# Value-type projections in units of 256 rows by 512 columns, one token tile per PSUM bank, with x loaded in two halves of tokens

### Which function is being tuned?

```python
z = x @ w_in                      # x: tokens x 1024
cuts = [W_A, 2 * W_A, 3 * W_A, 4 * W_A, 4 * W_A + 2 * H_A, ...]
qa, ka, va, oa, gates, qb, kb, vb = jnp.split(z, cuts, axis=-1)
logi = gates[..., :H_A]
logf = jax.nn.log_sigmoid(gates[..., H_A:])
# ka, va: keys and values of the mLSTM, 512 columns each ("mk", "mv")
# vb: values of three dilated attentions, 512 columns each ("v0", "v1", "v2")
# sqk = einsum(q, k) * weights(cumsum(logf), logi); state = sum of w * k * v
```

### What does the change do?

A value-type unit now covers 256 rows and all 512 columns, and a matmul is 512 columns wide. `mk`, `mv` and `v2` have eight token tiles and go through their weights in two runs of four tiles, so that their weights are loaded and converted twice (eight units each, not four); `v1` and `v0` stay at four. x is loaded and split in two halves of tokens, the second half while the first run of `mk` is computed. The warm-up shrinks, the far tiles get four buffers of half the depth, and the stages around `v0` move.

```diff
-WARM = 37
+WARM = 13
-        for half in range(2):
-            u += [(m, half, 0), (m, half, 1)]
-            u += [("mq", half + 2 * (m == "mv"), 0)]
+        for run in range(2):
+            u += [(m, run, p) for p in range(4)]
+            u += [("mq", run + 2 * (m == "mv"), 0)]
...
+    for j in range(4):
+        u += [("q2", j, 0)] + [("v2", j // 2, 2 * (j % 2) + p) for p in range(2)]
+    for j in range(4):
+        u += [("q1", j, 0), ("v1", 0, j)]
+    u += [("q0", 0, 0), ("v0", 0, 0), ("q0", 1, 0), ("v0", 0, 1), ("q0", 2, 0), ("q0", 3, 0), ("v0", 0, 2), ("v0", 0, 3)]
...
 AFTER = {
-    ("mk", 0, 1): ["gate"], ("mq", 0, 0): ["rows1"], ("mk", 1, 0): ["rows2"], ("mk", 1, 1): ["s_mk", "rows3"],
-    ("mv", 0, 1): ["cols"], ("mq", 2, 0): ["kt"], ("mv", 1, 1): ["s_mv"], ("mq", 3, 0): ["hist", ("head", 0)],
+    ("mk", 0, 3): ["gate"], ("mq", 0, 0): ["rows1"], ("mk", 1, 1): ["rows2"], ("mk", 1, 3): ["s_mk", "rows3"],
+    ("mv", 0, 3): ["cols"], ("mq", 2, 0): ["kt"], ("mv", 1, 3): ["s_mv"], ("mq", 3, 0): ["hist", ("head", 0)],
...
-    return {"v0": range(5, 7), "v1": range(3, 6)}.get(kind, range(3, 7))
+    return {"v0": range(4, 7), "v1": range(1, 7)}.get(kind, range(3, 7))
...
-            [("x_far", 16064, [P, 2, 2, SEQ], F32R)],
+            [("x_far", 16064, [P, 4, 2, SEQ // 2], F32R)],
```

On SyncE, and on TensorE in the gate product and in a value-type unit:

```diff
+                for i in range(2):
+                    sp.dma_start(raw[0][:, 512 * i:512 * i + 512], a["w"][0, :, 512 * i:512 * i + 512]).then_inc(first_in[i], 16)
+                    load_x(0, (i,))
+                load(1)
+                load_x(0, range(2, KT))
+                load(2)
+                load_x(1, range(0, 4))
+                load(3)
+                load_x(1, range(4, KT))
...
                     pe.wait_ge(gate_in, 16)
+                    pe.wait_ge(xlo, ALL_SPLIT)
...
-                            out = bank(banks[i // 2], i % 2 * 256, i % 2 * 256 + 256, slice(0, xh.shape[-1]))
-                            pe.matmul(out, xh, wh[:, k, :], start=kt == 0 and i % 2 == 0, stop=False, skip_group_check=True)
-                            pe.matmul(out, xh, wl[:, k, :], start=False, stop=False, skip_group_check=True)
-                            ins = pe.matmul(out, xl, wh[:, k, :], start=False, stop=kt == KT - 1, skip_group_check=True)
+                            pe.matmul(bank(b), xh, wh[:, k, :], start=kt == 0, stop=False)
+                            pe.matmul(bank(b), xh, wl[:, k, :], start=False, stop=False)
+                            ins = pe.matmul(bank(b), xl, wh[:, k, :], start=False, stop=kt == KT - 1)
```

On ScalarE (VectorE makes the low parts in the same order):

```diff
+                def split_x(i, ks):
+
+                    lo, hi = HALVES[i]
+                    for k in ks:
+                        act.wait_ge(*((x_late[k // 2], 16 * 2) if i else (x_in[k], 16)))
+                        act.copy(x_hi[:, k, lo:hi], x_raw[:, k, lo:hi]).then_inc(xhi, 1)
+
+                for i in range(2):
+                    first_unit(i)
+                    split_x(0, (i,))
+                convert(-1, CONVERT[-1][1:])
+                split_x(0, range(2, KT))
+                act.copy(xs2[:, :, 0:TD], x_raw[:, :, S0:S0 + TD]).then_inc(xhi, 1)
                 act.wait_ge(consts_in, 16 * 2)
...
                             v_out(kind, half, banks[:-2])
                             if s not in OUT_WEIGHTS.values():
                                 convert(s)
-                            gather_far(NEXT_HALF.get(UNITS[s], ()))
+                            if (kind, half) == ("mk", 0):
+                                split_x(1, (2 * p, 2 * p + 1))
...
-                pool.wait_ge(x_in[HALVED - 1], 16)
+                pool.wait_ge(x_in[4], 16)
                 pool.dma_start(ident[:, :], a["c_ident"]).then_inc(consts_in, 16)
                 pool.dma_start(vecs[:, :], a["vecs"]).then_inc(consts_in, 16)
```

More of the change, by code:

```diff
@@ L594, in program @@
             sem(n) for n in ("consts_in", "mask_in", "mconsts_in", "att_in", "vc_in", "res_in", "win_in"))
-        x_in = [sem(f"x_in{k}") for k in range(KT)]
+        x_in, x_late = [sem(f"x_in{k}") for k in range(KT)], [sem(f"x_late{k}") for k in range(KT // 2)]
         gate_in, first_hi, first_lo = sem("gate_in"), sem("first_hi"), sem("first_lo")
         first_in = [sem(f"first_in{i}") for i in range(2)]
-        half_in, half_hi, half_lo = ([sem(f"half_{n}{i}") for i in range(HALVED)] for n in ("in", "hi", "lo"))
         raw_in = [sem(f"raw_in{i}") for i in range(RAW0 + RAW_EXT)]
@@ L627, in program @@
         for kind, j, p in UNITS:
-            quiet = (kind.startswith("dn") and p < 3) or (kind in V_KINDS and not (j == 1 and p == 1))
+            quiet = (kind.startswith("dn") or kind in V_KINDS) and p < 3 and (kind, j) != ("v2", 0)
             parts_before.append(parts_before[-1] + quiet)
@@ L635, in used_up @@
                 return part_done, parts_before[u + 1]
+            if (kind, j) == ("v2", 0) and p < 3:
+                return far_used, 2 * p + 2
             if kind in V_KINDS:
-                return ps.full((kind, "samples"))
+                return ps.full((kind, "samples") if j == RUNS[kind] - 1 else (kind, j, v_banks(kind)[-1]))
             return ps.full((kind, j, len(chunks(kind)) - 1))
@@ L723, in far_step, with far_steps @@
         def far_step(u, k):
-            return 4 * (2 * UNITS[u][1] + UNITS[u][2]) + k
-        def far_steps(u):
-            n = far_step(u, 4)
+            return KT * UNITS[u][1] + 2 * UNITS[u][2] + k
+        def far_steps(u, k):
+            if UNITS[u] in (("k1", 2, 0), ("k1", 3, 0)):
+                return [2 * (UNITS[u][1] - 2) + k]
+            n = far_step(u, 4 + k)
             return [n] if UNITS[u][0] == "v2" and n < 2 * KT else []
-        LATER_HALF = {("q2", j, 0): (4 * j + 2, 4 * j + 3) for j in range(4)}
-        NEXT_HALF = {("k1", 2, 0): (0,), ("k1", 3, 0): (1,), ("v2", 0, 0): (5,), ("v2", 0, 1): (9,), ("v2", 1, 0): (13,)}
         def far_left(n):
@@ L739, in by_class @@
         def by_class(x, n):
-            return pattern(x[:, n % KT, BASE[0]:TOK], [BASE[1], 2], [1, 4], [4, P])
+            return pattern(x[:, n % KT, BASE[n // KT]:TOK], [1, 4], [4, P])
         def far_rows(n, part):
-            return x_far[:, n % 2, part, :].rearrange("p (t c i) -> p t c i", t=2, c=4)
+            return x_far[:, n % 4, part, :].rearrange("p (c i) -> p c i", c=4)
         def in_time(row, t, lo, hi):
@@ L845, in load, with load_x @@
                     sp.dma_start(raw[raw_slot(u)][:, :], a["w"][u]).then_inc(raw_in[raw_slot(u)], 16)
[L847 to L855, removed]
+                def load_x(i, ks):
+                    lo, hi = HALVES[i]
+                    for k in ks:
+                        sp.dma_start(x_raw[:, k, lo:hi], a["x"][:, k, lo:hi]).then_inc(x_late[k // 2] if i else x_in[k], 16)
+                for i in range(2):
[7 more added lines that the diff above has]
+                load_x(1, range(4, KT))
                 copies = []
@@ L864, in _ @@
                 n_copies = len(copies)
-                for u in range(2, NU):
+                for u in range(4, NU):
                     load(u)
@@ L974, in v_unit @@
                 def v_unit(u):
-                    kind, half, p = UNITS[u]
-                    wh, wl = (x[part_slot(u)][:, :].rearrange("p (k n) -> p k n", k=4) for x in (w_hi, w_lo))
+                    kind, run, p = UNITS[u]
+                    wh, wl = (x[part_slot(u)][:, :].rearrange("p (k n) -> p k n", k=2) for x in (w_hi, w_lo))
                     if u:
                         pe.wait_ge(wlo, u + 1)
-                    tiles, banks = v_tiles(kind), v_banks(kind)
-                    for k in range(4):
-                        kt = 4 * p + k
+                    banks = v_banks(kind)
+                    tiles = v_tiles(kind)[run * len(banks):]
+                    with_samples = run == RUNS[kind] - 1
+                    for k in range(2):
+                        kt = 2 * p + k
                         if u == 0:
                             pe.wait_ge(*((wlo, 1) if k else (first_lo, 1)))
-                        if u < 2:
-                            pe.wait_ge(*((half_lo[kt], 1) if u == 0 and kt < HALVED else (xlo, x_split(kt))))
+                        if (kind, run) == ("mk", 0):
+                            pe.wait_ge(xlo, kt + 1)
                         if kind == "v2":
@@ L989, in v_unit @@
                             pe.wait_ge(far_lo, n + 1)
-                        for i, tile in enumerate(tiles):
+                        for i, b in enumerate(banks):
+                            tile = tiles[i]
                             if tile == "near":
                                 pe.wait_ge(near_joined, 4)
[L994 to L997, removed]
+                            if kt == 0:
+                                begin((kind, run, b))
@@ L998, in v_unit @@
                             if kind == "v2":
-                                xh, xl = (x_far[:, n % 2, part, i * P:(i + 1) * P] for part in range(2))
```

(98 more changed lines are left out.)

55 lines of the change are left out of this document (23 added, 32 removed), and 2 rows, old and new, of the table AFTER.

### Where does the old version spend its time?

The page is one execution under the profiler, slowest core; times in us unless marked ns, Lnnn a source line. Parts: engine busy times, 40 slices in busy tenths (PEclk is TensorE's granted clock), DMA queues, the critical chain, the costliest instruction groups (busy, mean ns, idle before and its releaser), DMA issues.

```text
span 867.8 us, 17469 instructions; the slowest of 8 cores (863.1 to 867.8 us)
## 1 busy us (share of the span) xinstructions
PE 850.4 (98%) x7208; PEld 817.2 (94%) x7208; DVE 484.0 (56%) x994; ACT 365.1 (42%) x722; POOL 132.9 (15%) x172
## 2 busy tenths in 40 slices
PE   9999999999999999999989999999999999999995
PEld 9999998899999999998769999999999879999995
DVE  4256114676576555345876898885665583433223
ACT  4322324211245762233654687884443253443001
POOL 1100400123331002011504300000122222000011
PEclk9999999999999999999999999999999999999998
DMA  8375526111232213236935765556565954888820
GB/s 247 128 182 148 146 61 166 53 44 50 74 90 81 74 49 109 88 99 179 251 94 160 264 193 172 173 185 202 161 194 158 311 155 152 275 278 282 279 96 26
DMA packets 35679, 132.97 MB, mean 153 GB/s; under 512 B 4500, under 2 KB 5668, under 8 KB 34992
## 3 DMA queue, kind: packets, MB, share of 16 engines
q1 hardware_dynamic: 32624, 119.54, 44.6%
q0 software_dynamic: 2704, 12.18, 5.2%
q10 hardware_dynamic: 272, 0.14, 0.1%
HBM read 128.89 MB, written 9.77 MB: 160 GB/s over the span
## 4 chain that ended last, share of the span: by engine, by line
PE 92%; DVE 4%; DMA 2%; ACT 1%; issue 1%; SPq 0%; DVEq 0%; POOL 0%; ACTq 0%; POOLq 0%
PE ps L957 17%; PE ps L917 13%; PE ps L918 13%; PE ps L919 13%; PE ps L1003 7%; PE ps L1004 7%; PE ps L1005 7%; DMA w_raw<-in_w 2%; PE ps L1216 2%; PE ps L1344 1%; PE ps L1021 1%; PE ps L1020 1%; PE ps L1057 1%; PE ps L1182 1%; DVE c_rows L2318 1%
## 5 line engine op out<-in xcount | busy, mean ns | idle before, releaser
L1941 DVE TENSOR_TENSOR w_lo<-w_raw,w_hi 128x1024 fp32r<-128x1024 f32 x123 | 163.6, 1337 | 114.8 <-ACT w_hi L1380 113.7
L1380 ACT CAST w_hi<-w_raw 128x1024 fp32r<-128x1024 f32 x123 | 128.6, 1049 | 157.7 <-PE ps L919 81.5
L1003 PE MATMUL ps<-w_hi,x_hi 128*128 128x256 f32 x400 | 112.8, 282 | 0.0
L1004 PE MATMUL ps<-w_lo,x_hi 128*128 128x256 f32 x400 | 112.6, 281 | 0.0
L1005 PE MATMUL ps<-w_hi,x_lo 128*128 128x256 f32 x400 | 112.4, 281 | 0.0
L917 PE MATMUL ps<-x_hi,w_hi 128*128 128x264 f32 (+3 forms) x352 | 109.5, 311 | 0.5 <-DVE w_lo L1941 0.5
L918 PE MATMUL ps<-x_lo,w_hi 128*128 128x264 f32 (+3 forms) x352 | 108.7, 309 | 0.0
L919 PE MATMUL ps<-x_hi,w_lo 128*128 128x264 f32 (+3 forms) x352 | 108.6, 308 | 0.0
L1003 PEld LDWEIGHTS ps<-w_hi,x_hi 128*128 128x128 f32 x400 | 76.0, 190 | 0.8 <-issue 0.7
L1005 PEld LDWEIGHTS ps<-w_hi,x_lo 128*128 128x128 f32 x400 | 76.0, 190 | 0.0
L1004 PEld LDWEIGHTS ps<-w_lo,x_hi 128*128 128x128 f32 x400 | 75.9, 190 | 0.0
(11 more groups left out here) (417 smaller groups left out, 1881.1 us busy)
## 6 DMA issues: line engine op xcount, KB each, us to landing
w_raw<-in_w SPq DMA_DIRECT2D x165, 512.0 KB, 4.5
w_hi_plain<-in_w SPq DMA_DIRECT2D x20, 512.0 KB, 5.4
w_lo_plain<-in_w SPq DMA_DIRECT2D x20, 512.0 KB, 5.3
out_cache<-in_cache SPq DMA_DIRECT2D x8, 512.0 KB, 6.6
x_raw<-in_x SPq DMA_DIRECT2D x5, 516.0 KB, 11.7
vc<-in_vc POOLq DMA_DIRECT2D x1, 2304.0 KB, 15.6
out_cache<-in_cache SPq DMA_DIRECT2D x3, 672.0 KB, 8.1
kc<-in_kc POOLq DMA_DIRECT2D x1, 1728.0 KB, 10.1
```

Of the source, the lines that this page charges most:

```text
L1003: pe.matmul(out, xh, wh[:, k, :], start=kt == 0 and i % 2 == 0, stop=False, skip_group_check=True)
L1004: pe.matmul(out, xh, wl[:, k, :], start=False, stop=False, skip_group_check=True)
L1380: act.copy(w_hi[part_slot(v)][:, :], raw[raw_slot(v)][:, :]).then_inc(whi, 1)
L1941: dve.tensor_tensor(w_lo[s][:, :], raw[raw_slot(v)][:, :], w_hi[s][:, :].bitcast(F32), ALU.subtract).then_inc(wlo, 1)
```

### How long did it take before?

| what | value |
|---|---|
| time, median of 3 runs | 868.28 us (868.24 to 868.8) |
| profiled execution, its own time | 869.62 us |
| its span on the slowest core | 867.8 us (cores: 863.1 to 867.8) |
| TensorE matmul busy | 850.4 us (98%) |
| VectorE / ScalarE / GpSimd busy | 484.0 / 365.1 / 132.9 us |
| granted TensorE clock, mean of the cores | 0.995 to 0.997 |
| chain of waits, by engine | PE 92%, DVE 4%, DMA 2%, ACT 1%, issue 1% |
| first matmul on x | 11.5 us from the span's start |
| DMA over the span | 132.97 MB, mean 153 GB/s |

### What was expected?

TensorE bounds the kernel (busy 98%, 92% of the chain). 868.3 - 6.5 (wider products behind mk) + 1 (up to the gate) + 6.5 (wait behind it) + 2.5 (third row work) = 871.8, said as 872 us; range 863 to 879.

### What happened to the run time?

Slower: a run takes 1.9% more time than it did.

The changed kernel takes 885.06 us (median of 4 runs, 883.65 to 888.93) against 868.26 us (867.41 to 868.8): a ratio of 1.0191, 95% interval 1.0174 to 1.0208, so 16.8 us slower.

The account below looks back on a forecast made before the run.

Parts of the forecast that it names:

- Some 8 us saved: All value-unit and sample matmuls: 872 pairs of narrow products become wide ones, each saving 0.006 to 0.012 us.
- The first product begins near 7 us.: Start of the kernel: fewer warm-ups let the first product begin near 7 us instead of 11.5.
- About 4 us of waiting at each: Before the gate: TensorE waits about 4 us for the third unit's conversion behind the constants, and again for the last x halves.
- So the gate ends near 40 us.: End of the gate product: near 40 us, as before (39.6), with slightly more of mk left, +1 us.
- A wait of 5 to 7 us: Behind the gate: only 15.7 us of units are converted ahead, while the next conversion is done 22.6 us after the gate.
- The third piece of row work adds an estimated 2.5 us.: Behind the gate: the third piece of row work adds 2.5 us to the sum.

### Why was the prediction wrong?

The prediction said 872 us, 863 to 879; 885.06 was measured. The direction, slower, was right, and so were the places and lengths of the waits behind the constants, the x halves and the row work; the range and the size were not. Between a forecast rise of 3.7 us and the measured 16.8 lies above all one step that is missing from the sum, TensorE's clock after each wait: 8.7 us on the slowest core. A second term, the saving by wider products, was put too high, and a wait before `v0` was not forecast.

The main cause of the measured outcome is the order of ScalarE's and VectorE's work: shorter value units let TensorE run into conversions of weights that stand behind a late DMA or behind the gate's row work, 18.1 us of waits on the slowest core that the kernel before did not have, and four stretches at 0.50 to 0.58 of the clock behind them that lose 8.7 us more. With the row work alone moved one to two units later 9.4 us came back; with three of the waits filled by products of a constant, so that the waits stayed and the clock behind them did not fall, 5.2 us. With the row work later, the constants awaited later, the second half of x split earlier and the copies of the caches begun later, the same units took 865.56 us, 0.35% less than the kernel before.

Point by point:

- **"Some 8 us saved" by wider products.** Too much by more than half. With all the orders mended, wide products are 2.5 us faster than narrow ones (865.56 against 868.08), and by the medians of the cores 2.7 us are won in `v2` alone. The prediction had put 0.006 to 0.012 us on every wide product and taken the middle. By the starts, in these two kernels, one saves 0.012 us in `v2` (0.228 against a pair of 0.240) and 0.007 in `v1`, but only 0.003 in `mk`, `mv` and `v0` (0.232 and 0.233 against pairs of 0.235 and 0.236). That adds up to some 4.7 us; why the whole kernel gains only 2.5 stays open in part.
- **"The first product begins near 7 us."** It began at 7.6 on the slowest core, 6.8 at the median. It brought nothing: with the long warm-up back, the time was 886.04 us, the same.
- **"About 4 us of waiting at each"**, the constants before the third unit and the last x halves before the gate. Right: 3.5 and 3.7 us.
- **"So the gate ends near 40 us."** This step failed. It ended near 47.1 us on the slowest core. The prediction priced the waits and let TensorE go on at full speed behind them; it ran at half clock for 5.7 us in the third unit and for most of the gate product, 5.3 us lost together. Of the rest, 0.9 us is the prediction's own sum, for its terms (a start at 7, 96 products at 0.232 us, two waits of 4 us and the gate's 3.6 us) come to 40.9 and not 40, and about as much is the first product at 7.6 us, not 7, and small waits in the first two units.
- **"A wait of 5 to 7 us" behind the gate**, for weights that are converted behind the row work, which waits for the rope table. Right: 6.0 us on the slowest core, 2.1 to 5.3 on the others. Rope landed 9.7 us after its issue, and the conversion behind the row work followed 7.8 us after it, as before. Again the slow stretch behind it, 1.9 us, was missing.
- **"The third piece of row work adds an estimated 2.5 us."** Right: 2.6 us on every core, with a slow stretch behind it on two of the eight, not the slowest.
- **Not forecast at all:** a wait of 2.35 us before a unit of `v0` and 1.5 us of slow clock behind it. There two query units in a row are followed by a value unit, and its weights had not come: ScalarE waited 1.3 us for them until 413.5. On the other cores this wait was 1.2 to 1.8 us.

The clock lay in the open, but in one place only. Up to the attention the kernel before never lets TensorE idle for over 0.5 us, and no row there shows a lower clock; but in the attention, on its slowest core, it idles 2.0 us once, and soon behind that it runs at half clock (start, duration; then length, busy, granted clock, DMA share, GB/s):

```profile
437.67 0.49 PE L1162 MATMUL ps<-k,q 64*128 64x128 f32 x4 [1.97 <-issue]
...
440.00:441.00 1.00, 1.00 (x28) 0.50 0.33 126
```

The Trainium skill, "TensorE: Matmul & The Clock Gate", section "HAM oscillation — how this bites in real kernels", tells of a kernel whose tiles wait for a DMA and each start again at half rate. This case's trace agrees: 0.50 of the clock from 23.2 to 28.9 us, right behind a wait of 3.5 us. A forecast that adds waits should price a slow stretch behind each; here that would have been four times 1.5 to 2.7 us on the slowest core, and nothing behind its fifth wait.

The kernel in which only the start was mended (the constants awaited one unit later, the second half of x split in the first two units) shows that the waits can't be added one by one either. It took 888.83 us: both of the start's waits were gone, the gate product began 8 us earlier, and the wait behind it grew from 6 to 15 us, because the rope table then took 18.8 us to land. In the kernel with every order mended, and the copies of the caches later, it landed in 8.1.

### What carries over to other kernels?

When units of work on the busiest engine become shorter, look at each stage that the helping engines hold in a fixed order between them: what it waits for, and how many units are prepared ahead of it, in time and not in number. A wait on a matmul engine that had none costs its own length and often a stretch at half clock behind it, so price both. Before mending one wait, follow what its end releases: a wait ahead of a load that is late anyway gives nothing back until the load is mended too.

### What did the runs show of the hardware?

The halved clock does not follow the length of the wait alone. Behind the same 3.7 us wait the gate product's 64 matmuls took 3.4 to 6.0 us from first to last start on the eight cores of the changed kernel (3.3 to 3.4 on all the cores before). On one core a wait of 2.35 us before `v0` was followed by 0.51 of the clock, and one of 2.59 before `mv` by 1.00. That 2.59 us wait was followed by a slow stretch on two of eight cores in the changed kernel, on two with the long warm-up, and on seven where the three waits ahead of it had been filled with small matmuls. Those 15 to 26 matmuls kept the clock at 1.00 behind the waits that they filled, on all eight cores. Among the waits of 1.4 us and more in all the traces, up to the attention, the shortest with a slow stretch behind it was 1.8 us long, the longest without one 3.7.

The excess of a matmul over its columns depended on more than the width. 512 columns at 2.4 GHz are 0.2133 us, and the starts were 0.2333 us apart with tiles of x and 0.2279 with the gathered tiles, in one execution. Two products of 256 columns took 0.235 us in `mk` and `mv` and 0.240 with the gathered tiles, so with narrow products the gathered tiles are the slower ones. The Trainium skill, "TensorE: Matmul & The Clock Gate", section "Wait — 56ns, not 53.3ns?", gives about 2.5 ns over the columns' time for back-to-back matmuls (215.7 ns for 512 columns); here it is 15 to 20 ns, with a stationary operand loaded for each one, and the measurement decides.

One load of a 1,032 KB table, from GpSimd's queue, took 5.8 to 20.4 us from issue to landing over all the cores of these runs. It was 10.7 us at most in seven of the eight kernels, and 15.1 to 20.4 on every core of the one in which the gate ended early and the copies of the caches began at their old place. The DMA share does not tell the two apart: from issue to landing it was 0.95 to 1.10 beside the slow loads, and 0.95 beside one that took 7.0 us in the kernel with later copies. What makes the difference is open.
